# Dilated attention, last two head pairs: the rests of the output projection's rows on GpSimd instead of VectorE

### Which function is being tuned?

```python
def dilated_mixer(h, pos, w_in, g_q, g_k, rel_bias, w_o):
    B, S, _ = h.shape                                   # 1, 512, width 1024
    proj = (h @ w_in).reshape(B, S, N_DIL_GROUPS, 3, DIL_HEADS, DIL_HEAD_DIM)
    outs, lses = [], []
    for gi, (window, dilation) in enumerate(DIL_GROUPS):
        ...
        o, lse = dilated_group(q, k, v, pos, table, window, dilation)
        outs.append(o)
        lses.append(lse)
    o_all = jnp.stack(outs, axis=0)
    wts = jax.nn.softmax(jnp.stack(lses, axis=0), axis=0)
    o = jnp.einsum('gbsh,gbshd->bshd', wts.astype(o_all.dtype), o_all)
    return o.reshape(B, S, DIL_HEADS * DIL_HEAD_DIM) @ w_o
```

### What was edited?

The eight subtractions `h_lo = merged - h_hi` leave VectorE's list and enter GpSimd's. In pair 22 rows 0 and 1 come after the pair's first weight rest and row 2 after the masks of pair 23; in pair 23 rows 3 and 4 come after the first weight rest and rows 5 and 6 after the last one; row 7 comes in the tail before the sixth weight rest from the end.

```diff
         @block.gpsimd
...
+            def rows_lo(*ks):
+                for k in ks:
+                    pool.wait_ge(sg["h_hi"], sg.at("h_hi", k + 1))
+                    nc.gpsimd.tensor_tensor(self.h_lo[:, k, :], merged[:, k, :], self.h_hi[:, k, :].bitcast(F32), ALU.subtract)\
+                        .then_inc(sg["h_lo"], 1)
+
...
                     if n == done + 2 and SU[g] == 2:
                         mask(su(g, j, 1))
                     rest(n)
+                    if n == done and p == 22:
+                        rows_lo(0, 1)
+                    if n == done and p == 23:
+                        rows_lo(3, 4)
                 if until <= done + 2 and SU[g] == 2:
                     mask(su(g, j, 1))
                 done = until
                 if p < 23:
                     mask(su(*divmod(p + 1, 8), 0))
+                if p == 22:
+                    rows_lo(2)
+                if p == 23:
+                    rows_lo(5, 6)
             for n in range(done, len(units)):
+                if n == len(units) - 6:
+                    rows_lo(7)
                 rest(n)
...
         @block.vector
...
-            def rows_out(*ks):
-                for k in ks:
-                    v.wait_ge(sg["h_hi"], sg.at("h_hi", k + 1))
-                    nc.vector.tensor_tensor(self.h_lo[:, k, :], merged[:, k, :], self.h_hi[:, k, :].bitcast(F32), ALU.subtract)\
-                        .then_inc(sg["h_lo"], 1)
-
...
-                if p == 22:
-                    rows_out(0)
-                if p == 23:
-                    rows_out(3)
                 centre(g, j, 0, 0)
                 centre(g, j, 0, 1)
                 leads(g, j)
                 clear()
-                if p == 22:
-                    rows_out(1)
-                if p == 23:
-                    rows_out(4)
...
                 turned(g, j, 0, 0)
                 scale("q", p + 1)
-                if p == 22:
-                    rows_out(2)
-                if p == 23:
-                    rows_out(5)
                 raw("k", p + 2)
                 turned(g, j, 0, 1)
-                if p == 23:
-                    rows_out(6)
...
-            rows_out(7)
```

### What did one profiled run look like?

How to read it: one execution, slowest core, us unless ns; L and a number is a source line. 1 busy time by engine, 2 the same in 40 slices (tenths; PEclk the granted TensorE clock), 3 DMA queues, 4 the chain that set the end, 5 groups by cost and what they waited for, 6 DMA issues and landing times.

```text
span 3302.5 us, 61818 instructions
## 1 busy us (share of the span) xinstructions
PE 3165.5 (96%) x24900; PEld 2455.0 (74%) x24900; DVE 1894.5 (57%) x2413; ACT 1235.7 (37%) x2206; POOL 1300.0 (39%) x750
## 2 busy tenths in 40 slices
PE   7999899999999999999999998888999999999999
PEld 3466688887778778788887876666688888488887
DVE  7377465564454545665555775555567555753444
ACT  4455421224545555531224533333322224232223
POOL 0145244445555555444444331100255443044444
PEclk9999999999999999999999998899999999999999
DMA  8242254443434333245443221000155443033332
GB/s 311 53 127 85 70 192 147 172 171 107 111 93 120 114 100 99 66 170 171 159 172 105 73 75 35 10 14 20 65 199 177 134 159 106 13 91 100 97 96 89
DMA packets 284539, 368.68 MB, mean 112 GB/s; under 512 B 63352, under 2 KB 212380, under 8 KB 274076
## 3 DMA queue, kind: packets, MB, share of 16 engines
q1 hardware_dynamic: 280060, 354.72, 33.7%
q10 hardware_dynamic: 4256, 10.81, 0.8%
HBM read 352.87 MB, written 12.58 MB: 111 GB/s over the span
## 4 chain that ended last, share of the span: by engine, by line
PE 64%; issue 14%; DVE 8%; POOL 6%; ACT 3%; DVEq 2%; DMA 1%; ACTq 1%; SPq 1%; POOLq 0%
PE ps L585 10%; PE ps L586 10%; PE ps L589 10%; POOL w_lo L573 5%; PE ps L2168 2%; PE ps L2169 2%; PE ps L2170 2%; PE ps L1410 2%; PE ps L1316 1%; PE ps L2197 1%; PE ps L1422 1%; PE ps L2199 1%; PE ps L2198 1%; PE ps L1433 1%; PE ps L3140 1%
## 5 line engine op out<-in xcount | busy, mean ns | idle before, releaser
L573 POOL TENSOR_TENSOR w_lo<-w_raw,w_hi 128x1024 fp32r<-128x1024 f32 x288 | 714.3, 2480 | 986.7 <-ACT w_hi L564 986.7
L585 PE MATMUL ps<-h_hi,w_hi 128*128 128x512 f32 x2304 | 901.2, 391 | 10.0 <-DVE h_lo L995 3.7
L586 PE MATMUL ps<-h_hi,w_lo 128*128 128x512 f32 x2304 | 899.1, 390 | 0.0
L589 PE MATMUL ps<-h_lo,w_hi 128*128 128x512 f32 x2304 | 822.9, 390 | 0.0
L564 ACT ACTIVATE w_hi<-w_raw 128x1024 fp32r<-128x1024 f32 x288 | 305.6, 1061 | 1062.6 <-PE ps L589 1053.8
L585 PEld LDWEIGHTS ps<-h_hi,w_hi 128*128 128x128 f32 x2304 | 433.5, 188 | 104.9 <-POOL w_lo L573 6.8
L589 PEld LDWEIGHTS ps<-h_lo,w_hi 128*128 128x128 f32 x2304 | 433.7, 188 | 90.4
L586 PEld LDWEIGHTS ps<-h_hi,w_lo 128*128 128x128 f32 x2304 | 433.9, 188 | 89.3
L2094 POOL TENSOR_TENSOR w_lo<-w_raw,w_hi 128x512 fp32r<-128x512 f32 x208 | 269.9, 1311 | 290.9 <-ACT w_hi L2358 287.2
L995 DVE TENSOR_TENSOR h_lo<-big,h_hi 128x512 fp32r<-128x512 f32 x100 | 243.0, 2430 | 228.0 <-ACT h_hi L564 227.9
L748 DVE SCALAR_TENSOR_TENSOR big<-yT,cond,big 128x2048 f32<-128x2048 f32 x63 | 178.2, 2828 | 82.2 <-DMA yT<-in_ada_w 81.8
(11 more groups left out here) (560 smaller groups left out, 5347.2 us busy)
## 6 DMA issues: line engine op xcount, KB each, us to landing
w_raw<-in_mlp_w SPq DMA_DIRECT2D x128, 512.0 KB, 3.6
yT<-in_ada_w SPq DMA_DIRECT2D x56, 1024.0 KB, 5.8
w_raw<-in_dil_w_in SPq DMA_DIRECT2D x192, 256.0 KB, 3.0
w_raw<-in_ffn_w_up SPq DMA_DIRECT2D x176, 256.0 KB, 3.0
w_raw<-in_ffn_w_down SPq DMA_DIRECT2D x44, 512.0 KB, 3.6
h_free<-in_ada_w SPq DMA_DIRECT2D x18, 1024.0 KB, 5.0
w_raw<-in_ab_w_in SPq DMA_DIRECT2D x70, 256.0 KB, 2.9
yT<-in_ada_w SPq DMA_DIRECT2D x32, 512.0 KB, 6.3
```

The costliest lines, as they stand in the source:

```text
L573: self.nc.gpsimd.tensor_tensor(self.w_lo[:, s, :], self.w_raw[:, s, :], self.w_hi[:, s, :].bitcast(F32), ALU.subtract).then_inc(sg["w_spli ...
L585: self.nc.tensor.matmul(out, w_hi, h_hi, start=start, stop=False)
L586: self.nc.tensor.matmul(out, w_lo, h_hi, start=False, stop=False)
L589: return self.nc.tensor.matmul(out, self.w_hi[:, s, lo:lo + P], self.h_lo[:, h, :], start=False, stop=stop)
```

### How fast was the old version?

| what | value |
| --- | --- |
| median of 3 runs | 3307.8 us (3301.95 to 3309.61) |
| profiled execution: its time, its span | 3304.4 us, 3302.5 us |
| busy share TensorE, VectorE, ScalarE, GpSimd | 96%, 57%, 37%, 39% |
| chain that ended last: TensorE, issue, VectorE, GpSimd | 64%, 14%, 8%, 6% |
| granted TensorE clock, mean | 0.984 of full speed |

### What did the forecast say?

TensorE, 96% busy, was taken to set the pace; 3.9 - 1.0 + 4.0 + 0.6 = 7.5 us on top of 3307.8 us gave a likeliest time of 3315 us, range 3307 to 3320.

### What happened to the run time?

About level: a run takes 0.25% more time than it did.

| | before | after |
| --- | --- | --- |
| median of 16 runs each, same chip | 3305.72 us | 3314.86 us |
| ratio after / before, 95% interval | | 1.0025 (1.0016 to 1.0034) |
| span of the profiled execution | 3302.5 us | 3311.6 us |
| the stage of the change | 53.4 us | 63.7 us |

A forecast was written before the change was run, and what follows sets the result against it.

The forecast's parts named there:

- What counts is the place in GpSimd's list, not its spare time.: Pairs 22 and 23: eight subtractions go from VectorE (0.69 us each) to GpSimd (1.29 us), which has time to spare.
- Row 2 comes behind a weight rest and two mask copies; TensorE stands still for 3.9 us.: Pair 22: row 2's rest would be ready about 1369.8; TensorE began its products at 1365.9, so some 3.9 us wait.
- the way in which the forecast could have failed: Not slower, at 3307.8 us, if both stalls only ate waits that the norm and later loads impose anyway.
- The second weight rest ahead of row 5 needs a rounding that waits for TensorE's end of row 4, so this wait moves along and adds to the first, 4.0 us.: Pair 23: rows 5 and 6 behind two weight rests; row 5's rest ready at 1384.5, TensorE began at 1380.5; 4 us more.
- About 1.0 us comes back, and row 7 costs 0.6 us.: Pair 23: VectorE centres without row 3's 0.69 us, row 4's 0.29 us wait goes; row 7's rest comes straight before use.
- The sum, 7.5 us.: Whole change: 3.9 - 1.0 + 4.0 + 0.6 = 7.5 us slower, all on TensorE, with nothing behind it to absorb it.

### Why was the prediction right?

The kernel became 0.25% slower (interval 0.16 to 0.34%, 8.3 us). The subtractions of rows 2 and 5 stand in GpSimd's list behind work that ends late, so that TensorE stops twice, for 3.70 and 3.76 us, and then runs at half clock for some 3.3 us each time. With the subtractions of rows 2, 5 and 6 moved forward in the same list, on the same engine, the ratio to the kernel before was 1.0003 (0.9992 to 1.0015) and the stage, the 53 us in which the change acts, took 53.42 us, against 53.43 us before and 63.7 us with the change.

The forecast was 3315 us and the median was 3314.86 us. That the two meet so closely is luck: the forecast added 7.5 us to 3307.8 us, while the 16 runs of the kernel before had a median of 3305.72 us and the medians lie 9.1 us apart. Whether the slowdown is over 0.2%, to which the forecast gave 0.56, the interval leaves open.

- *What counts is the place in GpSimd's list, not its spare time.* Right. GpSimd was 40% busy and had stood idle for 3.35 us just ahead of the block that made row 2 late.
- *Row 2 comes behind a weight rest and two mask copies; TensorE stands still for 3.9 us.* Right: it waited 3.70 us. With the rests of rows 5 and 6 put back on VectorE, the wait for row 2 was the only long one, and the stage still took 58.48 us, 5.05 us more than before, so nothing later in it absorbed the wait. From the end of the stage, the first rounding of the next layer's weights, to the third it took 13.67 us before, 13.68 us with the change and 13.65 us here, so nothing there absorbed it either. That was the way in which the forecast could have failed.
- *The second weight rest ahead of row 5 needs a rounding that waits for TensorE's end of row 4, so this wait moves along and adds to the first, 4.0 us.* Right that it moves along and adds: 3.76 us with both waits, and still 3.71 us when the rest of row 2 alone was put back on VectorE and TensorE began row 5 4.7 us earlier in the stage. The link is another one. With the change ScalarE did not stand idle for that rounding; it stood behind ScalarE's exponentials and the roundings of rows 5 and 6, and the exponentials waited for VectorE's softmax steps and so for TensorE's products of 1375.76 us. The size is in part luck: the two weight rests took 2.48 us, not the 3.06 us of the forecast, and began 3.37 us behind the first product of row 4, not 2.83 us as before, so that two errors of some 0.55 us cancel.
- *About 1.0 us comes back, and row 7 costs 0.6 us.* Half right. The waits for row 1 (0.29 us), row 3 (0.84 us) and row 4 (0.29 us) went, but the wait for row 0 grew from 0.21 to 0.83 us, which the sum didn't have, and row 7 cost 0.51 us. With rows 2, 5 and 6 in better places such gains and costs cancel: 53.42 against 53.43 us. The relief of VectorE was worth no more than GpSimd's longer subtractions took.
- *The sum, 7.5 us.* Too small for the stage, which grew by 10.25 us. The waits alone make 7.2 us; the missing term is the clock. In the kernel before it stood at 1.00 all through this stretch, and the forecast priced the products behind the stops at that pace, without a reason. Behind each stop the granted clock was about 0.5 for some 3.3 us, and the products that take 2.87 us took 4.37 and 4.19 us: 3.1 us in all, with the transposes behind them. With TensorE kept at work during the stops by products that nobody reads, and the subtractions in the same late places, the clock stayed at 1.00 and the stage took 60.66 us, 3.0 us less. The interval of the whole time, 5.3 to 11.2 us, holds both 7.5 and 10.25 us, so that the forecast met the median says little about this term; the trace does.

The price of the clock could have been read from the kernel before, in another layer, where TensorE once stops for 3.72 us (a line of its timeline, and a window behind it):

```profile
366.28 0.47 PE L585 MATMUL ps<-h_hi,w_hi 128*128 128x512 f32 x1 [3.72 <-DVE h_lo L995]
```

```profile
367.00:370.00 3.00, 3.00 (x8) 2.31 (x8) 1.96 (x1) 0.00 (x0) 1.41 (x1) 0.50 0.67 188
```

From 366.82 to 370.69 us eleven products start 0.39 us apart in the mean instead of 0.23, about 1.6 us lost behind this stop.

### What carries over to other kernels?

When an operation moves to another engine, look for what stands ahead of it in that engine's list, and when that ends, before its own length. Here 1.28 us instead of 0.69 cost no more than the relief of the other engine gave back, and standing behind 3.3 and 2.5 us of work that was not needed yet cost all. If what stands ahead hangs, even by way of other engines, on the engine that will wait for you, the delay moves along with it: here two such waits added up. Each of the four stops of TensorE measured here (3.70 to 3.88 us) had a price of its own behind it, some 1.5 us of half clock. Look in the trace of before for a stop of that length, and count its price with the wait.

### What did the runs show that was not expected?

The clock did not always fall at the moment when the work came back. Behind the first stop of the changed kernel the very first product was slow (0.77 us), while behind the second stop the products ran at full clock from 1387.98 to about 1389.2 us and then fell to half, with TensorE at work all the time. With the rests of rows 5 and 6 put back on VectorE, the stop ahead of row 2 behaved in this second way, too. The price was about the same, 1.3 to 1.6 us for the twelve products behind a stop.

A weight rest on GpSimd took longer when VectorE made a row rest beside it. In the trace of before, GpSimd's weight rests from 1378 to 1390 us, min/median/max in ns:

```profile
L2094 POOL TENSOR_TENSOR w_lo<-w_raw,w_hi x4: 1287/1299/1811, 1380.2 to 1388.8; 128x512 fp32r<-128x512 f32 x4
```

The one of 1.81 us ran beside VectorE's rest of row 6 and a small operation after it that took 1.26 us; with the row rests gone from VectorE the pair of weight rests took 2.48 us instead of 3.06. The Trainium skill, page "SBUF — State Buffer", section "Who interferes with whom", says that a VectorE instruction with two inputs in SBUF contends with a GpSimd instruction that reads SBUF. The 1.81 us agree with that. So does the kernel with the rests of rows 5 and 6 alone put back on VectorE, where the pair took 2.99 us:

```profile
1385.24 2.99 POOL L2094 TENSOR_TENSOR w_lo<-w_raw,w_hi 128x512 fp32r<-128x512 f32 x2 [5.49 <-ACT w_hi L2373]
```

In the other three kernels, with rows 5 and 6 on GpSimd, it took 2.49 to 2.54 us. In the kernel before nothing waited for these 0.6 us.
